# Two of the four weight sums of each unit pair on VectorE instead of GpSimd, in the dense loop of a hybrid trunk

## What was changed

VectorE makes `s3` and `s4`; GpSimd keeps `s1` and `s2`. VectorE makes them for the next pair right after its second addition of a pair's products and ahead of the split of the next pair's chunk 0 (for the first pair of a part: during the down projection before it). ScalarE's copies of chunks 1 and 3 now wait for VectorE's count, those of chunks 0 and 2 for both GpSimd sums. The load of a buffer's next weights waits for VectorE's count in place of GpSimd's.

```diff
@@ SyncE, before a buffer is loaded again
-                sp.wait_ge(pool_sums, 4 * (p - OPEN + 1))
+                sp.wait_ge(vector_sums, 4 + 2 * (p - OPEN + 1))
@@ GpSimd
-                made = 4 * (p - OPEN)
-                a11, a12, a21, a22, s1, s2 = (rs[:, i, :] for i in (0, 1, 2, 3, 4, 5))
+                made = 2 * (p - OPEN)
+                a11, a21, a22, s1, s2 = (rs[:, i, :] for i in (0, 2, 3, 4, 5))
                 pool.wait_ge(pair_landed[slot], 32 * (n + 1))
                 g.tensor_tensor(s1, a21, a22, ALU.add).then_inc(pool_sums, 1)
                 pool.wait_ge(pool_sums, made + 1)
                 g.tensor_tensor(s2, s1, a11, ALU.subtract).then_inc(pool_sums, 1)
-                g.tensor_tensor(a21, a11, a21, ALU.subtract).then_inc(pool_sums, 1)
                 pool.wait_ge(pool_sums, made + 2)
-                if n:
-                    pool.wait_ge(lo_ready[3], p - OPEN - 1)
-                elif p > OPEN:
-                    slot_done(pool, ring_at(DENSE_U + 2 * OPEN - 1))
-                g.tensor_tensor(s4[:, :], a12, s2, ALU.subtract).then_inc(pool_sums, 1)
-                pool.wait_ge(pool_sums, made + 4)
@@ ScalarE, chunk_hi
-                act.wait_ge(pool_sums, 4 * (p - OPEN) + (2, 3, 3, 4)[c])
+                if c % 2 == 0:
+                    act.wait_ge(pool_sums, 2 * (p - OPEN + 1))
+                else:
+                    act.wait_ge(vector_sums, 4 + 2 * (p - OPEN) + (c + 1) // 2)
@@ VectorE
+            def weight_sums(p):
+
+                rs, s4 = weights_of(p)
+                slot, n = pair_slot(p)
+                a11, a12, a21, s2 = (rs[:, i, :] for i in (0, 1, 2, 5))
+                dve.wait_ge(pool_sums, 2 * (p - OPEN + 1))
+                tt(a21, a11, a21, ALU.subtract).then_inc(vector_sums, 1)
+                if not n and p > OPEN:
+                    arrived(DENSE_U + 2 * OPEN - 1)
+                tt(s4[:, :], a12, s2, ALU.subtract).then_inc(vector_sums, 1)
+                dve.wait_ge(vector_sums, 4 + 2 * (p - OPEN + 1))
@@ VectorE, dense_open
+                weight_sums(OPEN)
                 chunk_lo(OPEN, 0)
@@ VectorE, pair
                 tt(u3[:, :], u2[:, :], bank[3], ALU.add).then_inc(dve_sums, 1)
                 if more:
+                    weight_sums(p + 1)
                     chunk_lo(p + 1, 0)
@@ VectorE, down
                     else:
+                        if j == DFT - 2:
+                            weight_sums((e + 1) * DFT)
                         chunk_lo((e + 1) * DFT, j - (DFT - 2))
```

## The computation

```python
def swiglu(h, w_gate, w_up, w_down):
    return (jax.nn.silu(h @ w_gate) * (h @ w_up)) @ w_down
```

## Where the time went without the edit

| quantity | value |
|---|---|
| median time of 3 runs | 1687.69 us |
| profiled execution: time | 1687.43 us |
| profiled execution: span of the trace | 1685.9 us |
| TensorE busy (matmuls) | 1615.9 us (96%) |
| VectorE busy | 1167.3 us (69%) |
| ScalarE busy | 828.6 us (49%) |
| GpSimd busy | 503.9 us (30%) |

### Profiler output for the unedited kernel

How to read it: one execution, slowest core, us unless ns; L and a number is a source line. 1 busy time by engine, 2 the same in 40 slices (tenths; PEclk the granted TensorE clock), 3 DMA queues, 4 the chain that set the end, 5 groups by cost and what they waited for, 6 DMA issues and landing times.

```text
span 1685.9 us, 26866 instructions
## 1 busy us (share of the span) xinstructions
PE 1615.9 (96%) x10452; PEld 1435.5 (85%) x10452; DVE 1167.3 (69%) x1473; ACT 828.6 (49%) x1038; POOL 503.9 (30%) x747
## 2 busy tenths in 40 slices
PE   5799999999999999999999999979999999999996
PEld 5799999999999999998887887667888777777874
DVE  6877476558748739837685875378557766865988
ACT  4255463334425425533453643257447655755774
POOL 7678650033757327304378100020000000000002
PEclk9899999999999999999999999989999999999998
DMA  4523224355322323235422234099659867976995
GB/s 161 124 74 98 81 70 127 115 203 221 116 88 101 107 82 113 101 121 144 112 83 79 89 117 122 1 360 391 214 184 331 329 221 256 378 250 222 367 355 211
DMA packets 99523, 291.58 MB, mean 173 GB/s; under 512 B 27408, under 2 KB 27536, under 8 KB 99264
## 3 DMA queue, kind: packets, MB, share of 16 engines
q1 hardware_dynamic: 84912, 245.98, 43.2%
q0 software_dynamic: 9568, 33.73, 5.6%
q10 hardware_dynamic: 4912, 10.10, 2.0%
HBM read 261.52 MB, written 28.24 MB: 172 GB/s over the span
## 4 chain that ended last, share of the span: by engine, by line
PE 86%; DVE 7%; POOL 2%; ACT 2%; issue 1%; DMA 1%; ACTq 0%; DVEq 0%; POOLq 0%; SPq 0%
PE acc L2411 28%; PE acc L2744 9%; PE acc L2746 8%; PE acc L2745 8%; PE side L2411 8%; PE acc L2457 2%; PE acc L2742 2%; PE acc L2633 2%; PE acc L2634 2%; PE acc L2635 2%; PE side L2633 2%; PE side L2634 2%; PE side L2635 2%; PE acc L2743 2%; DVE rot L1641 1%
## 5 line engine op out<-in xcount | busy, mean ns | idle before, releaser
L1641 DVE TENSOR_TENSOR mwl<-mraw,mwh 128x1024 fp32r<-128x1024 f32 x288 | 337.5, 1220 | 68.6 <-ACT mwh L1526 67.9
L1526 ACT ACTIVATE mwh<-mraw 128x1024 fp32r<-128x1024 f32 x288 | 288.1, 1053 | 60.0 <-PE acc L2746 32.9
L2411 PE MATMUL acc<-xh,wh 128*128 128x264 f32 (+1 forms) x808 | 215.3, 326 | 4.5 <-DVE xl L1641 3.3
L1641 DVE TENSOR_TENSOR wl<-raw,wh 128x1024 fp32r<-128x1024 f32 x126 | 161.9, 1285 | 70.9 <-ACT wh L1117 70.5
L2411 PE MATMUL acc<-xl,wh 128*128 128x264 f32 (+1 forms) x808 | 206.8, 316 | 0.0
L2411 PE MATMUL acc<-xh,wl 128*128 128x264 f32 (+1 forms) x808 | 206.0, 315 | 0.0
L1117 ACT ACTIVATE wh<-raw 128x1024 fp32r<-128x1024 f32 x126 | 132.4, 1052 | 118.0 <-PE acc L2411 87.2
L2744 PE MATMUL acc<-mwh,xth 128*128 128x512 f32 x432 | 171.4, 397 | 7.9 <-ACT ytok L1602 5.4
L2745 PE MATMUL acc<-mwh,xtl 128*128 128x512 f32 x432 | 169.2, 392 | 0.0
L2746 PE MATMUL acc<-mwl,xth 128*128 128x512 f32 x432 | 169.1, 391 | 0.0
L2411 PEld LDWEIGHTS acc<-xh,wh 128*128 128x128 f32 x808 | 134.1, 190 | 18.3 <-DVE xl L1641 4.8
(11 more groups left out here) (627 smaller groups left out, 4014.2 us busy)
## 6 DMA issues: line engine op xcount, KB each, us to landing
mraw<-in_W SPq DMA_DIRECT2D x288, 512.0 KB, 5.8
raw<-in_W SPq DMA_DIRECT2D x126, 512.0 KB, 3.7
rs_b<-in_W SPq DMA_DIRECT2D x20, 512.0 KB, 4.3
rs_a<-in_W SPq DMA_DIRECT2D x18, 512.0 KB, 4.4
xg_d<-zero POOLq DMA_DIRECT2D x15, 512.0 KB, 11.2
xt<-xg_d POOLq DMA_DIRECT2D x8, 512.0 KB, 8.0
yg_d<-ytok POOLq DMA_DIRECT2D x8, 512.0 KB, 5.4
pbuf<-in_s5m POOLq DMA_DIRECT2D x16, 192.0 KB, 3.0
```

The source lines that it names most:

```text
L1526: a.activation(mwh[w][:, :], mraw[j % RAWS][:, :], ACT.Copy).then_inc(wide_hi, 1)
L1641: return v.tensor_tensor(out, a, b, op)
L2411: ins = mm(out, w, x[:, t0:t1], start=first and i == 0, stop=last and i == 2)
```

## A guess before measuring

TensorE was taken to bound the loop, VectorE second: about 1.3 us more per pair, 1.2 to 1.5 us back, 16 pairs costing 0 to 3 us, taken as 1, giving 1688.5 us, from 1685.5 to 1695.

## Measured

Run time went up by 0.66%.

The kernel with the change takes 1698.43 us (median of 4 runs, 1696.84 to 1699.99), the kernel before 1687.33 us beside it (4 runs, 1685.99 to 1688.06): a ratio of 1.0066, 95% interval 1.0054 to 1.0078. It is 11.1 us slower. The profiled execution took 1697.92 us, its span is 1696.4 us.

What follows compares the result with a forecast made beforehand.

Steps and rivals of the forecast that it cites:

- TensorE sets the loop and has nothing to gain: Dense loop: TensorE, busy all 10.00 us of the window, bounds it and has no idle time to give up.
- the slack within a part: Loop pairs: slack is used up first, then 0.1 to 0.2 us over TensorE's pace costs 0 to 3 us over 16 pairs.
- The price of the two sums: VectorE, each pair: two added subtractions of 512 elements, nearest row 0.69 us, give it about 1.3 us more.
- That GpSimd stretches VectorE: VectorE beside GpSimd's sums: the fourth chunk's split took 1.78 us, 1.09 more; a full chunk 1.98 against 1.21.
- the loss beside GpSimd: VectorE, each pair: of some 2.7 us lost, about half, 1.2 to 1.5 us, goes with two of four GpSimd sums.
- VectorE's cycle stays at 10.1 to 10.5 us: VectorE, each pair: its cycle after the change stays around TensorE's pace of about 10.22 us.
- the same small excess: Each of 16 following pairs: VectorE 0.1 to 0.2 us over TensorE's pace, costing 0 to 3 us in all, taken as 1.
- The slower rival: GpSimd's sums hit VectorE's new sums and first chunk: cycle 10.8 us, 16 pairs lose 0.5 each, 1696 us; slower by over 0.2%: 0.30.
- The place of the new sums: VectorE's order: new sums stand ahead of the addition the seventh product waits for, which comes 1.3 us later; TensorE can lose.

## Looking back

### Why the prediction was wrong

The change made the kernel 11.1 us slower (1687.3 to 1698.4 us, ratio 1.0066). Forecast were 1688.5 us, a range from 1685.5 to 1695 us, and most likely a change of less than 0.2%.

**The main cause.** VectorE's cycle per pair of units grew from 10.3 to 11.0 us, against the 10.2 us that TensorE needs, so that TensorE came to wait for the addition ahead of a pair's seventh product. And in the first pair of the loop that addition came 3.1 us too late at once, behind which TensorE ran at half its clock in the profile. The steady stalls cost 3.4 and 3.7 us in the two full parts of 8 pairs, the event in the first part (3 pairs) 5.7 us. Two runs show the two causes apart, with all the moved work left where the change put it. With ScalarE's copy of a pair's first product put ahead of another operation of its queue, the kernel took 1691.9 us and the full parts took 80.2 us each, as before the change. With GpSimd in addition held back in the first pair, until VectorE had made the late addition, it took 1687.8 us, 0.9998 of the time of before.

**What held.** TensorE sets the loop and has nothing to gain. VectorE stands next to it: what is put on it counts as soon as the slack within a part no longer covers how far its cycle lies above TensorE's. The price of the two sums, forecast as 1.3 us, was 1.32. That GpSimd stretches VectorE was right too: with GpSimd's two sums each made twice, and VectorE's work unchanged, the kernel took 1713.9 us.

**What was a little over-sized.** Of the loss beside GpSimd, some 2.7 us per pair by the forecast and 2.8 us in a cycle of the kernel before, the forecast let 1.2 to 1.5 us go with two of four sums. The two sums that stayed still cost 1.5 to 1.7 us (in one cycle 2.20 and 1.96 us for the split of two chunks, VectorE's subtraction that leaves the low half of 1024 combined weights per partition, which takes 1.23 and 1.21 us alone), so 1.1 to 1.3 us came back.

**The step that failed** is "VectorE's cycle stays at 10.1 to 10.5 us". It added and took away busy time, and left out the wait that the relief would lay bare. VectorE's first addition of a pair needs ScalarE's copy of the pair's first product. ScalarE makes that copy behind its rounding of the results of the pair before, and that rounding needs VectorE's last multiplication of the pair before. Before the change another operation of VectorE, the split of the fourth chunk, was stretched beside GpSimd to 1.78 us and covered that round trip. At 0.68 us it no longer does, and VectorE idles 0.46 us per pair. The sum is then 10.3 + 1.3 - 1.2 + 0.46 = 10.9 us, against 11.0 measured. Without the idle time it is 10.4 us: with the copy put earlier the cycle was 10.37 us, inside the forecast's bounds, and no stall was left in the full parts. At that cycle VectorE still falls back some 0.15 us per pair on TensorE, which the slack takes up within the 8 pairs of a part.

**What was missing altogether** is the first pair. The forecast gave every pair the same small excess. But in the first pair VectorE still finishes the pairs ahead of the loop, and GpSimd's sums for the third pair land on VectorE's new fourth sum (1.78 us, against 0.68 alone) and on the split behind it (2.18 us, against 1.22). From the start of the sixth product to that of the seventh 4.73 us went by, 1.46 before the change. Behind that delay of 3.3 us TensorE ran at the lower clock for a while, and its matmuls took some 2.5 us longer for it in this profile. With GpSimd held back there the sum took 0.68 us and the split 1.22, the wait fell from 3.1 to 1.0 us, and the clock did not fall.

**The slower rival.** The forecast named as its strongest way to a slower end that GpSimd's two sums land on the new VectorE sums and the first split, with a cycle of 10.8 us and 1696 us. It came true as described in the first pair alone: in the 17 later pairs VectorE's new sums took 0.68 to 0.70 us. That the full parts came out near its numbers (11.0 us, and 1698.4 us in all) is luck, as half a microsecond of their cycle is the idle time, which it did not have.

**The place of the new sums**, which the forecast saw as the danger (the addition "comes 1.3 us later in VectorE's order"), was not the reason in the full parts. With the fourth sum moved behind that addition they took 84.0 and 84.2 us, as with the change. VectorE never waits for TensorE in a stalled cycle there, so that an order inside its cycle shifts the stall and does not remove it.

### What to carry to other kernels

When an engine runs within a few per cent of the one that sets the time, add up its cycle with its waits, not its busy time alone: an operation that gets faster can uncover a round trip to the next engine that it had hidden, as the 0.46 us per pair here. After work is moved between two engines that hinder each other, look at where the rest of the slower one's work now falls, and at the first pass of a loop by itself, where buffers and queues stand otherwise than in the steady state. A wait of one engine can be cured in the order of another: here two operations of ScalarE changed places, no work was taken away, and the two full parts gave back the 7.1 us that they had lost.

### What the runs showed of the hardware

In these rows VectorE and GpSimd do not share their way to the on-chip memory in small portions. In the changed kernel VectorE split one chunk from 673.78 us on (2.20 us) and the next from 676.25 (1.96 us), each with two operands in that memory. GpSimd made two sums beside them:

```profile
673.58 1.33 POOL L970 TENSOR_TENSOR rs_b<-rs_b 128x512 f32<-128x512 f32 x1 [6.10 <-DMA rs_b<-in_W]
674.98 2.14 POOL L972 TENSOR_TENSOR rs_b<-rs_b 128x512 f32<-128x512 f32 x1
```

The first sum is nearly as fast as alone (1.29 us) and ends at 674.91; the chunk that started 0.2 us behind it ends at 675.98, 1.07 us later, about as if it had only then begun (1.21 us alone). The second sum then ends at 677.12, 1.14 us after that chunk, and the next chunk at 678.21, 1.09 us after that sum: the two engines take turns by whole operations. VectorE's additions of 264 elements from an accumulator bank took 0.41 to 0.43 us in every place of the loop, beside GpSimd or not. The Trainium skill says so on the page "SBUF — State Buffer", section "Who interferes with whom": a VectorE instruction with two inputs in SBUF contends with a GpSimd instruction that reads SBUF, what they contend for is an exclusive lock, and a VectorE instruction with at most one such input (outside the two-port modes) does not contend. These rows agree with each of the three.

TensorE's granted clock fell to 0.50, the level of 1.2 GHz, around the idle time of 3.10 us in the changed kernel, and from 431.51 to 436.79 us its matmuls started 0.22 us apart. The addition in front came 3.3 us late and the part lost 5.7 us. But the length of a stall alone does not say whether the clock falls. Stalls of up to 1.5 us, in this kernel and in the one with the later fourth sum, were followed by matmuls at the full pace of 0.12 us. In the kernel in which GpSimd makes its sums twice, the clock stayed at 1.00 behind a stall of 3.08 us, and fell to 0.50 for 3.4 us behind one of 1.76 us (start us, us; in brackets the wait):

```profile
436.09 0.39 PE L2649 MATMUL side<-x22h,wh 128*128 128x264 f32 x1 [3.08 <-DVE gt L1641]
436.32 0.29 PE L2650 MATMUL side<-x22l,wh 128*128 128x264 f32 x1
436.44 0.28 PE L2651 MATMUL side<-x22h,wl 128*128 128x264 f32 x1
...
665.42 0.39 PE L2649 MATMUL side<-x22h,wh 128*128 128x264 f32 x1 [1.76 <-DVE gt L1641]
...
667.05 0.42 PE L2649 MATMUL acc<-x11h,wh 128*128 128x264 f32 x1
667.27 0.42 PE L2650 MATMUL acc<-x11l,wh 128*128 128x264 f32 x1
```

So the lower clock belongs to the profiles that show it in the first part (the changed kernel's and that of the earlier copy alone), and not to every stall of 3 us. Whether the first part would be shorter by it no run shows: with the sums made twice that part took 35.37 us at full clock, with other stalls in its place, against 35.46 us.
